# Expert pairs: one tile's weights read in place, the other's staged by block, and a sixth weight slot

**Profile.** One profiled execution on the slowest core, in us unless ns is written; L12 is line 12 of the kernel. 1 busy time (PEld: TensorE's weight loads), 2 busy tenths in 40 slices (PEclk: granted clock), 3 DMA queues, 4 the chain that ended last, 5 costly groups with the idle time before them and its releaser, 6 DMA issues.

```text
span 1203.8 us, 16465 instructions
## 1 busy us (share of the span) xinstructions
PE 1043.0 (87%) x5263; PEld 620.6 (52%) x5263; DVE 637.2 (53%) x1133; ACT 353.8 (29%) x548; POOL 213.0 (18%) x343
## 2 busy tenths in 40 slices
PE   7999998973997878798999899889928997799997
PEld 6999997851332322234677677655413332333342
DVE  2323326566453444262559999773383644455626
ACT  3231225112342333240322132460022433334420
POOL 5333334000121111112400000000001121122130
PEclk9999999995999888899999899999968998999998
DMA  9451202059999999985604121300299999999945
GB/s 286 124 170 71 71 1 108 36 231 376 364 414 406 377 394 412 401 317 221 222 17 140 30 71 64 106 14 35 95 378 377 403 411 390 402 399 372 367 162 210
DMA packets 74652, 284.19 MB, mean 236 GB/s; under 512 B 15787, under 2 KB 34431, under 8 KB 48831
## 3 DMA queue, kind: packets, MB, share of 16 engines
q1 hardware_dynamic: 58312, 242.63, 52.3%
q10 hardware_dynamic: 5383, 20.85, 5.0%
q0 software_dynamic: 10912, 20.10, 4.5%
HBM read 273.53 MB, written 27.26 MB: 250 GB/s over the span
## 4 chain that ended last, share of the span: by engine, by line
PE 57%; DMA 20%; DVE 13%; issue 3%; SPq 2%; ACT 2%; ACTq 0%; DVEq 0%; POOL 0%; POOLq 0%
PE ps L1118 14%; PE ps L1315 12%; DMA ring<-in_moe_w_down_dram 11%; DMA ring<-in_moe_w_up_dram 6%; PE ps L1134 6%; PE ps L1330 6%; PE ps L1166 5%; PE ps L1150 5%; PE ps L1243 3%; DVE arena L1906 2%; DVE ring L1906 2%; PE ps L1301 2%; PE ps L1418 1%; DMA arena<-x_rows_dram,now 1%; SPq L516 1%
## 5 line engine op out<-in xcount | busy, mean ns | idle before, releaser
L1315 PE MATMUL ps<-arena 128*64 128x512 f32 x1152 | 273.2, 630 | 41.0 <-DVE arena L1765 38.8
L1315 PEld LDWEIGHTS ps<-arena 128*64 128x64 f32 x1152 | 87.2, 145 | 222.4 <-issue 159.2
L1764 DVE COPY arena<-ring 128x1024 f32 x144 | 99.0, 687 | 114.4 <-SPq L593 70.0
L1330 PE MATMUL ps<-arena 128*64 128x512 f32 x576 | 131.5, 598 | 21.2 <-DVE arena L1781 21.2
L1134 PE MATMUL ps<-arena,ring 128*128 128x296 f32 x512 | 134.0, 424 | 7.1 <-DVE arena L1884 4.7
L1118 PE MATMUL ps<-hT_hi,w_hi 128*128 128x296 f32 x384 | 116.7, 304 | 7.6 <-PE ps L1118 6.7
L1134 PEld LDWEIGHTS ps<-arena,ring 128*128 128x128 f32 x512 | 99.6, 196 | 39.6 <-DVE arena L1884 5.2
L713 ACT COPY arena<-ring 128x1024 f32 x72 | 75.1, 1043 | 140.6 <-SPq L593 62.0
L1118 PE MATMUL ps<-hT_hi,w_lo 128*128 128x296 f32 x384 | 115.2, 300 | 0.0
L1118 PE MATMUL ps<-hT_lo,w_hi 128*128 128x296 f32 x384 | 115.1, 300 | 0.0
L1765 DVE COPY arena<-ring 128x1024 f32 x144 | 98.6, 685 | 0.0
(11 more groups left out here) (288 smaller groups left out, 1295.3 us busy)
## 6 DMA issues: line engine op xcount, KB each, us to landing
ring<-in_moe_w_gate_dram SPq DMA_DIRECT2D x64, 1024.0 KB, 7.9
ring<-in_moe_w_up_dram SPq DMA_DIRECT2D x64, 1024.0 KB, 10.2
ring<-in_moe_w_down_dram SPq DMA_DIRECT2D x64, 1024.0 KB, 10.5
ring<-in_sc_w_in_dram SPq DMA_DIRECT2D x12, 1024.0 KB, 12.2
ring<-y_rows_dram ACTq DMA_DIRECT2D x6, 1024.0 KB, 6.9
ring<-in_cf_w_pw_dram SPq DMA_DIRECT2D x4, 1536.0 KB, 15.5
ring<-in_sc_w_out_dram SPq DMA_DIRECT2D x2, 2048.0 KB, 7.9
x_rows_dram<-ring ACTq DMA_DIRECT2D x8, 512.0 KB, 2.6
```

The lines of the kernel that those rows point to most:

```text
L1315: ins = nc.tensor.matmul(ps[own, B_GU, :], xT_e[:, k, own], w_gu[:, x, c, i * 2 * F:(i + 1) * 2 * F], start=(k == 0), stop=(k == C - 1))
L1330: ins = nc.tensor.matmul(ps[own, B_Y + half, :], hidT[:, k, own], w_dn[:, x, k, half * DH:(half + 1) * DH], start=(k == 0), stop=(k == FK ...
L1764: nc.vector.tensor_copy(as_gu(w_gu[:, 0, c, :]), gu_chunk(ranks[0], c))
```

**Timings so far.**

| what | value |
|---|---|
| runs | 1200.18, 1204.30, 1204.42 us; median 1204.3 us |
| span of the profiled execution | 1203.8 us |
| PE, DVE, ACT busy | 1043.0 (87%), 637.2 (53%), 353.8 us (29%) |
| chain that ended last, by engine | PE 57%, DMA 20%, DVE 13%, issue 3% |
| gate-up products L1315 | 1152 instructions, 273.2 us busy |
| staging copies on VectorE L1764, L1765 | 144 each, 687 and 685 ns |
| staging copies on ScalarE L713, L714 | 72 each, 1043 and 1042 ns |
| expert loads | 64 x 3 MB, each matrix 7.9 to 10.5 us from issue to landing |
| DMA share at 905 to 915, 940 to 1037, 1037 to 1100 us | 1.01, 1.00, 0.99 |
| PE busy at 940 to 1037 us | 82.33 us of 97 |

**Computes.**

```python
hid = jax.nn.silu(jnp.einsum("nd,edf->nef", x, w_gate)) * jnp.einsum("nd,edf->nef", x, w_up)
out = jnp.einsum("nef,efd->nd", hid * gate[:, :, None], w_down)   # d = 1024, f = 256, float32
```

**Change tried.** A pair still has two tiles of 64 rows. TensorE now loads the rank of the first tile into a register and reads that tile's weights in the ring, at an address made from it. Only the second tile's weights are staged, in four buffers of one contraction block (512 numbers) that go round: VectorE stages the eight gate-up blocks, ScalarE the four down blocks. TensorE counts the blocks it has used in `chunk_used`, and SyncE loads a slot anew when that count says that its weights are used, no longer when they are copied. The smaller staging area leaves room for a sixth slot, in the arena; SyncE now lets three loads instead of two be under way before it passes one on. In the second layer the arena slot is loaded as the second of the early ones. The first six experts count at least one row each, so that each has a tile.

```diff
-    SLOTS = 5
+    SLOTS = 6
-    SHARED, H_SLOT = SLOTS - 2, SLOTS - 1
+    SHARED, H_SLOT, ARENA_SLOT = SLOTS - 3, SLOTS - 2, SLOTS - 1
...
-        w_gu = arena[:, at:at + 2 * NCH * UNIT].rearrange("p (x c n) -> p x c n", x=2, c=NCH)
-        w_dn = arena[:, at:at + 2 * FK * D].rearrange("p (x k n) -> p x k n", x=2, k=FK)
+        CHUNK = (PER - 1) * UNIT
+        STAGED = 4
+        staged = arena[:, at:at + STAGED * CHUNK].rearrange("p (b x n) -> p b x n", b=STAGED, x=PER - 1)
+        CHUNKS = C + 2 * FK
+        def buffer_of(c):
+            return staged[:, c % STAGED]
...
-        LAG = 2
+        MIX_LAG, LAG = 2, 3
+        EARLY_ORDER = [(0, 1, 2, SHARED, ARENA_SLOT, H_SLOT), (0, ARENA_SLOT, 1, 2, SHARED, H_SLOT)]
...
-                sp.wait_ge(gu_ready[layer], NCH * ((upto + 1) // 2) + 1)
-                sp.wait_ge(dn_ready[layer], FK * ((upto + 1) // 2) + 1)
+                steps_over = (upto + (PER - 1)) // PER
+                sp.wait_ge(chunk_used[layer], steps_over * CHUNKS + (chunks - CHUNKS + AHEAD))
...
+                elif place(n) == ARENA_SLOT:
+                    if layer == 0:
+                        sp.wait_ge(proj_done, 2 * NT)
+                    else:
+                        sp.wait_ge(b_mixed, C * len(NORM_PIECES))
+                    sp.wait_ge(state_out, 16 * (3 + 2 * layer))
...
+                def own_rank(s):
+                    rank = pe.value_load(tab[0:1, bass.ds(PER * s + T_RECORD, 1)], min_val=0, max_val=E - 1)
+                    pe.wait_ge(weights_ready, rank + (SEQ_EXP[l] + 1))
+                    return rank
...
-                    for c in range(NCH):
-                        pe.wait_ge(gu_ready[l], NCH * s + (c + 2))
-                        for i in range(2):
-                            k = 2 * c + i
-                            for x in range(2):
-                                own = slice(x * R, (x + 1) * R)
-                                ins = nc.tensor.matmul(ps[own, B_GU, :], xT_e[:, k, own],
-                                                       w_gu[:, x, c, i * 2 * F:(i + 1) * 2 * F],
-                                                       start=(k == 0), stop=(k == C - 1))
-                        ins.then_inc(gu_used[l], 1)
+                    for k in range(C):
+                        pe.wait_ge(dve_staged[l], C * s + (k + 1))
+                        for x in range(PER):
+                            own = slice(x * RT, (x + 1) * RT)
+                            w = gate_up_piece(rank, k) if x == 0 else buffer_of(k)[:, x - 1, :]
+                            ins = nc.tensor.matmul(ps[own, B_GU, :], xT_e[:, k, own], w, start=(k == 0), stop=(k == C - 1))
+                        ins.then_inc(chunk_used[l], 1)
...
+                step(nc.vector.tensor_scalar(cnt[:, 0, 0:EARLY], cnt[:, 0, 0:EARLY], 1.0, None, ALU.max))
...
+                    for k in range(C):
+                        if not first or k >= STAGED:
+                            wait_buffer(s, k)
+                        nc.vector.tensor_copy(as_gate_up(buffer_of(k)[:, 0, :]), gate_up_piece(rank, k)).then_inc(dve_staged[l], 1)
+                        if k == STAGED - 1 and not first:
+                            copy_y(before, second)
```

More of the change, by code:

```diff
@@ L49, in build_decoder_step @@
     R = P // 2
[L50 to L54, removed]
+    PER = 2
+    RT = P // PER
+    TILES = (PAIRS - E) // RT + E
+    NPAIR = -(-TILES // PER)
+    CAP = -(-T // RT)
+    TAB = 52
+    assert TILES + PER <= TAB <= P and PAIRS > 4 * P and TAB % PER == 0
     BLANK = 1 << 13
@@ L87, in build_decoder_step @@
         ring_base = (nc.sbuf_base + 31) // 32 * 32
-        ring = sb("ring", [P, SHARED * SLOT + C * T + DIAGS * P + C * SB + NT * D + D])
+        RING = SHARED * SLOT + C * T + DIAGS * P + C * SB + NT * D + D
+        KC = C // 2
+        WORK = 4640
+        ARENA = 2 * C * T + 4 * KC * P + WORK
+        room = sb("room", [P, RING + ARENA])
+        ring, arena, slots = room[:, 0:RING], room[:, RING:RING + ARENA], room[:, 0:SLOTS * SLOT]
+        base = ring_base + 4 * RING
         assert C * T + DIAGS * P + C * SB >= SLOT
@@ L225, in build_decoder_step @@
         FK = F // P
[L227 to L230, removed]
-        w_gu = arena[:, at:at + 2 * NCH * UNIT].rearrange("p (x c n) -> p x c n", x=2, c=NCH)
-        at += 2 * NCH * UNIT
-        w_dn = arena[:, at:at + 2 * FK * D].rearrange("p (x k n) -> p x k n", x=2, k=FK)
-        at += 2 * FK * D
+        UNIT = 2 * F
+        assert DH == UNIT and C == 8 and FK == 2
+        CHUNK = (PER - 1) * UNIT
+        STAGED = 4
+        at = SLOTS * SLOT - RING
+        staged = arena[:, at:at + STAGED * CHUNK].rearrange("p (b x n) -> p b x n", b=STAGED, x=PER - 1)
+        at += STAGED * CHUNK
+        CHUNKS = C + 2 * FK
+        assert CHUNKS % STAGED == 0
+        def buffer_of(c):
+            return staged[:, c % STAGED]
+        AHEAD = CHUNKS - C + 1
         x_rows, xT_e, y_rows = [arena[:, at + i * D:at + (i + 1) * D] for i in range(3)]
+        x_at_arena = at
         at += 3 * D
@@ L242, in build_decoder_step @@
         tail = ring[:, SHARED * SLOT:SHARED * SLOT + 6 * D]
-        picked = [tail[:, 2 * D * b:2 * D * (b + 1)] for b in range(3)] + [work[:, 2 * D * b:2 * D * (b + 1)] for b in range(2)]
-        at = C * T
+        picked = [tail[:, 2 * D * b:2 * D * (b + 1)] for b in range(3)] + [arena[:, C * T:C * T + 2 * D], arena[:, ARENA - 2 * D:ARENA]]
+        at = x_at_arena
+        assert C * T + 2 * D <= at and at + 2 * D <= ARENA - 2 * D
         gate_y = [[arena[:, at + (2 * t + c) * P:at + (1 + 2 * t + c) * P] for c in range(2)] for t in range(NT)]
-        assert C * T + 2 * NT * P <= 2 * NCH * UNIT
+        assert at + 2 * NT * P <= x_at_arena + 2 * D
         def z_bank(t):
@@ L407, in raw_chunk, with gate_up_piece, down_piece, as_gate_up @@
             return w[:, c * KC:(c + 1) * KC, p.col:p.col + P]
-        LAG = 2
+        MIX_LAG, LAG = 2, 3
+        assert LAG <= SLOTS - PER + 1
+        EARLY_ORDER = [(0, 1, 2, SHARED, ARENA_SLOT, H_SLOT), (0, ARENA_SLOT, 1, 2, SHARED, H_SLOT)]
         def slot(n):
[L412 to L429, removed]
+            return slots[:, place(n) * SLOT:(place(n) + 1) * SLOT]
+        slots_gu = slots.rearrange("p (s u k f) -> p s u k f", s=SLOTS, u=3, k=C)
+        slots_dn = slots.rearrange("p (s u k n) -> p s u k n", s=SLOTS, u=3, k=FK)
+        def gate_up_piece(rank, k):
+            return slots_gu[:, bass.ds(rank % SLOTS, 1), 0:2, k, :]
+        def down_piece(rank, k, half):
+            return slots_dn[:, bass.ds(rank % SLOTS, 1), 2, k, half * DH:(half + 1) * DH].rearrange("p s n -> p (s n)")
+        def as_gate_up(ap):
+            return ap.rearrange("p (o u f) -> p o u f", o=1, u=2)
+        DOWNS = [(C + 2 * k + half, k, half) for k in range(FK) for half in range(2)]
+        def record(engine, s, first, n):
+            return nc.values_load_multi_w_load_instructions(tab[0:1, bass.ds(PER * s + (T_RECORD + first), n)],
                                                             engines=(engine,), min_val=0, max_val=E - 1)[1]
-        def last_duo(eng):
-            return eng.value_load(tab[0:1, T_LAST:T_LAST + 1], min_val=PAIRS // P - 1, max_val=NDUO - 1)
+        def last_pair(eng):
+            return eng.value_load(tab[0:1, T_LAST:T_LAST + 1], min_val=PAIRS // P - 1, max_val=NPAIR - 1)
         lower, upper = slice(0, R), slice(R, P)
@@ L498, in load_expert @@
             def load_expert(layer, r, which=None, upto=None):
-                s = ring[:, r % SLOTS * SLOT:(r % SLOTS + 1) * SLOT]
+                s = slots[:, r % SLOTS * SLOT:(r % SLOTS + 1) * SLOT]
                 u = C * F
@@ L504, in load_expert, with wait_used, wait_gate_up_used, wait_down_used @@
                 e1 = bass.ds(e, 1)
[L505 to L518, removed]
-                sp.wait_ge(gu_ready[layer], NCH * ((upto + 1) // 2) + 1)
-            def wait_down_copied(layer, upto):
-                sp.wait_ge(dn_ready[layer], FK * ((upto + 1) // 2) + 1)
-            def wait_copied(layer, upto):
-                wait_gate_up_copied(layer, upto)
-                wait_down_copied(layer, upto)
+                gate = w_gate[layer, e1].rearrange("e (p k) f -> p (e k f)", k=C)
+                up = w_up[layer, e1].rearrange("e (p k) f -> p (e k f)", k=C)
+                down = w_down[layer, e1].rearrange("e (p k) d -> p (e k d)", k=FK)
+                if upto is not None:
+                    wait_gate_up_used(layer, upto)
+                sp.dma_start(s[:, 0:u], gate, **cond).then_inc(slot_loaded[r % SLOTS], 16)
+                sp.dma_start(s[:, u:2 * u], up, **cond).then_inc(slot_loaded[r % SLOTS], 16)
+                if upto is not None:
+                    wait_down_used(layer, upto)
+                sp.dma_start(s[:, 2 * u:3 * u], down, **cond).then_inc(slot_loaded[r % SLOTS], 16)
+            def wait_used(layer, upto, chunks):
+                steps_over = (upto + (PER - 1)) // PER
```

(148 more changed lines are left out.)

66 lines of the change are left out of this document (31 added, 35 removed).

**After the run.** Run time went up by 0.74%.

| | before | after |
|---|---|---|
| median | 1204.3 us (1196.5 to 1205.6, 7 runs) | 1210.95 us (1210.0 to 1213.3, 7 runs) |
| ratio | 1 | 1.0074, 95% interval 1.0050 to 1.0097 |
| span of the profiled execution | 1203.8 us | 1210.5 us |

The kernel became slower. Its median lies 6.7 us higher, and its profiled execution is 6.7 us longer; the ratio, which is taken over all runs of both kernels, says 0.74%, some 9 us (6 to 12 us by its interval). First its page: the span, the busy times, the chain by engine, the costliest groups that answer to the table of before, and the expert loads.

The account below looks back on a forecast made before the run. Weight transfers were taken to bound both expert stages first, TensorE last. Idle transfers 7 + 4 us, rank loads 5 us, less 2 us for earlier products, made 14 us more: 1218 us, range 1203 to 1234.

Parts of the forecast that it names:

- The idle stretch: Start of each expert stage, all slots full: DMA idles until first gate-up ends, 11 us (before 3) and 15 us (before 3).
- Its price: Time the idle DMA costs: 7 us in the first stage after the row gather, 4 us in the second.
- TensorE's load of a rank: Each pair on TensorE: rank load mostly hidden behind queued products, 0.4 us over 13 TensorE-bound pairs, 5 us slower.
- Products 1 us sooner behind a stage's last landing: End of each stage's transfers: products start about 1 us sooner after the last landing, 2 us back.
- The way to the other side: Both stages: early products release slots in time, second stage's early load saves its whole 8 us, 1196 us; faster 0.14.

**Why the prediction was right, and where its sizes were off.**

The forecast was 1218 us, slower by 14 us; the kernel took 1210.95 us, slower by 6.7 us between the medians and by some 9 us by the ratio over all runs. The direction came out by the mechanism that was forecast; its prices were mostly too large.

The main cause of the measured outcome is that slots come free later. The kernel before released a slot when its weights were copied, so the first loads that reuse a slot were issued at 289 and 902 us. The changed kernel reads one tile of a pair in the slot itself and releases a slot only behind products of TensorE, so these loads are issued at 306.5 and 916.9 us, behind the first gate-up products; until then the DMA engines stand nearly still, with a share of 0.23 at 300 to 310 us and 0.10 at 905 to 915 us where it was 1. Up to the last landing that products wait for (220 of 262 us in the first stage, 132 of 264 us in the second) the DMA engines were busy nearly all the time (a share of 0.99 at 310 to 512 us), so what they lose comes back only if they move more later; TensorE can't make it up. In the kernel before, holding back nothing but the first release of each stage in this way made it 1229.7 us, 1.0227 times as long, and late release throughout made it 1229.2 us, 1.0203 times as long. The sixth slot pays most of this back: without it the changed kernel took 1229.5 us, 1.0202 times as long as the kernel before, with it 1210.95 us, 1.0074 times. By these ratios late release costs some 24 us and the sixth slot gives back some 15 us, about an expert's transfer in each stage; the measured 9 us are left. What TensorE loses is contained in these figures and too small to be told apart by them.

- **The idle stretch, forecast as 11 us in the first stage and 15 in the second.** Right in length: from some 297.5 to 307.5 us and from 903.5 to 917.5 us, 10 and 14 us, nothing but a gather of rows was moved. The first came some 4 us later than forecast.
- **Its price, forecast as 7 us in the first stage and 4 in the second.** Too large in sum, and the split was the other way round. Counted from the landing of the first gathered rows to the last landing that products wait for, the first stage became 1.3 us shorter and the second 5.2 us longer, 3.9 us in all. The step took the transfers outside the idle stretch as unchanged. But from 260 to 290 us they moved 414 GB/s instead of 393, because the sixth slot was free to load, and from 310 to 512 us 418 instead of 395, so 3.5 MB lost at 290 to 310 us were made up by 512 us. Part of that came from the third load under way: with two the rate of 310 to 512 us was 408 GB/s. In the second stage 5.4 MB were lost, and the early load and the faster stretch behind gave back 4.5 MB; the rest is 2 us. Some 3.6 us more went to loads behind the one that was waited for: when it landed, 1.5 MB more had been moved than before. In the first stage, too, kernels with three loads under way had moved 1.4 to 2.2 MB more at the matching landing than those with two.
- **TensorE's load of a rank, forecast as 0.4 us for each of 13 pairs, 5 us.** Too large. A pair takes 12.67 us instead of 12.56, 0.1 us more, or some 1.4 us in all. These 0.1 us don't stand at the load of the rank: the next gate-up products follow the down products with no gap (1066.63 + 3.65 = 1070.28, and they start at 1070.29 us). They stand ahead of the down products, which start 0.24 us after the copy that they wait for instead of 0.12. These products now read one tile's weights at an address made from a register; what of it costs the time was not separated. Ahead of a stage's first products, where nothing is queued, the load may show a little: they start 3.3 us after the rows' landing, before 3.1. The Trainium skill says in "TensorE: Matmul & The Clock Gate", Part 1, "Architectural detail: the array is 16× 32×32, not 1× 128×128", that TensorE's queue holds 64 instructions; the missing gap fits a queue that is filled ahead, and no run here shows the queue's depth.
- **Products 1 us sooner behind a stage's last landing, forecast as 2 us back.** Right in sign: the wait from landing to product fell from 1.70 us (511.19 to 512.89) to 0.94 us (512.82 to 513.76). But the gate-up products behind it took 9.46 us instead of 7.09 in the first stage, where TensorE had waited longer and its granted clock had a mean of 0.66 of 2.4 GHz over 510 to 520 us, so part of it ran at the lower level, 1.2 GHz; before it was 1.00.
- **The way to the other side, no waits for slots and 1196 us.** It did not come about: slots were waited for in both stages, and in the second the early load's 3.1 MB stand against 5.4 MB lost in the idle stretch.

**What to carry to other kernels.**

Staging buffers are also slots: a copy that is off the critical path may be what frees a buffer early, so when you remove it, count how much data can be ahead of its use before and after, and look at the first moment at which all buffers are full. In a stage bound by transfers an idle stretch of the DMA engines at its start stays in the end time, unless the same change lets them move more later. A better mean rate of transfers isn't yet a better time: look at when the load that is waited for lands, and at how much was moved for loads behind it.

**What was not expected of the hardware.**

A third load in the queue raised the rate of 400 to 512 us from 405 to 419 GB/s in the changed kernel and from 399 to 419 in the kernel before, and neither became faster by more than its interval. In the changed kernel the 30th expert of the first stage, the one that the last three pairs wait for, landed at 512.8 us with three loads and at 513.7 us with two; the first gathered rows had landed at 293.9 us in both. What was moved more belonged to the loads behind it. From 160 us to the landing of this expert the kernels with two loads had moved 105.7 MB (before the change) and 105.4 MB (after it), those with three 107.1 and 107.6 MB; and from 512 to 530 us the changed kernel with two loads still moved 391 GB/s, with three 263. A likely reading, not shown here, is that each of the 16 DMA engines goes on to the next load by itself while a landing waits for the slowest. The Trainium skill's "DMA: Bandwidth & Descriptors", "Why a DMA increments its semaphore by 16 and not by 1", says that the engines finish independently and that only the full count means that all has landed; the two landings above do not speak against it, and no run here shows single engines. In the kernel before the same load landed at 506.7 us with three loads and at 511.2 with two; but the two executions that these landings come from are 6.4 us apart in span, where the medians are 1.9 us apart, so most of this difference may be that of the executions. The execution of the changed kernel with two loads is also the longest of its ten (1218.9 us), and its rate may not be typical; that stays open.

Twice the copying on VectorE and ScalarE left the transfers at 419 GB/s: copies of this kind did not slow them here. And halving a copy did not halve its time: 425 ns for 512 numbers in each partition against 687 for 1024 on VectorE, 619 against 1043 on ScalarE.
